# Delta rule: regrouping the block inverse's steps, both token tiles of a level together

### What does this kernel compute?

```
decay = exp(gc_i - gc_j)                       # lower triangle, gc = running sum of log decays
m     = strict_lower(beta * (k k^T) * decay)
u, w  = solve (I + m) x = [v * beta, k * beta * exp(gc)]
for each chunk:
    v_new = u - w @ state
    o     = (q * exp(gc)) @ state + (q k^T * decay, lower) @ v_new
    state = state * exp(gc_last) + k_decayed^T @ v_new
o = rms_norm(o) * norm_gain * silu(z)          # then o @ w_out
```

### Which lines change?

Only the order within the lists of PE, ACT and DVE is edited. No instruction is added or dropped.

- PE: within a level both tiles stand together. `decay_rows` of both tiles come first in a turn, `inv_T_64` of tile 1 moves from the head of the next turn to the end of its own, and `prod_64` of both tiles comes ahead of the second `read_state` and `out_second`.
- ACT: `out_squares` of group b - 1 moves from ahead of `decays_out(n, 1)` to behind the copies of `prod_32`. The copy of `prod_64` of tile 1 comes ahead of the split.
- DVE: `inv_T_64` of tile 1 comes ahead of `out_second` and the split instead of behind them. `query_keys` comes ahead of `right_side` and the inverse's steps, and `out_variances` moves from between the two `lows` to behind `out_first`.

```diff
--- before.py
+++ after.py
@@ -1245,44 +1245,44 @@
             def solve_first():
 
                 prod_32(0, 0)
+                prod_32(0, 1)
                 inv_32(0, 0)
-                prod_32(0, 1)
+                inv_32(0, 1)
+                inv_T_32(0, 0)
+                inv_T_32(0, 1)
                 prod_64(0, 0)
-                inv_T_32(0, 0)
-                inv_32(0, 1)
+                prod_64(0, 1)
                 inv_T_64(0, 0)
-                inv_T_32(0, 1)
-                prod_64(0, 1)
+                inv_T_64(0, 1)
 
             def delta(b):
 
                 n = b + 1
                 decay_rows(n, 0)
+                decay_rows(n, 1)
                 new_first(b)
-                inv_T_64(b, 1)
                 key_pairs(n, 0)
-                decay_rows(n, 1)
+                key_pairs(n, 1)
                 state_of(b)
-                key_pairs(n, 1)
                 prod_32(n, 0)
+                prod_32(n, 1)
                 read_state(b, 6, 8)
                 out_first(b)
                 inv_32(n, 0)
-                prod_32(n, 1)
+                inv_32(n, 1)
+                inv_T_32(n, 0)
+                inv_T_32(n, 1)
                 new_second(b)
                 prod_64(n, 0)
-                inv_T_32(n, 0)
+                prod_64(n, 1)
                 read_state(b, 2, 0)
-                inv_32(n, 1)
+                out_second(b)
                 inv_T_64(n, 0)
-                inv_T_32(n, 1)
-                out_second(b)
-                prod_64(n, 1)
+                inv_T_64(n, 1)
 
             def delta_last():
 
                 new_first(3)
-                inv_T_64(3, 1)
                 turn_gated(0)
                 turn_gated(1)
                 state_of(3)
@@ -1790,17 +1790,17 @@
                 n = b + 1
                 decays_out(n, 0)
                 new_out(b, 0)
-                if b:
-                    out_squares(b - 1, 0)
-                    out_squares(b - 1, 1)
                 decays_out(n, 1)
                 state_out(b)
                 prod_32(n, 0)
                 prod_32(n, 1)
+                if b:
+                    out_squares(b - 1, 0)
+                    out_squares(b - 1, 1)
                 new_out(b, 1)
                 prod_64(n, 0)
+                prod_64(n, 1)
                 split(FIRST["gdn_z"] + 8 + b)
-                prod_64(n, 1)
 
             def delta_last():
 
@@ -2769,38 +2769,38 @@
             def solve_first():
 
                 query_keys(0, 0)
+                query_keys(0, 1)
                 inv_32(0, 0)
-                query_keys(0, 1)
+                inv_32(0, 1)
                 inv_T_32(0, 0)
-                inv_32(0, 1)
+                inv_T_32(0, 1)
                 inv_T_64(0, 0)
-                inv_T_32(0, 1)
+                inv_T_64(0, 1)
                 z_gate(7)
 
             def delta(b):
 
                 n = b + 1
-                inv_T_64(b, 1)
                 lows(n, (0,))
+                lows(n, (1,))
+                query_keys(n, 0)
+                query_keys(n, 1)
+                right_side(b)
+                inv_32(n, 0)
+                inv_32(n, 1)
+                inv_T_32(n, 0)
+                inv_T_32(n, 1)
+                out_first(b)
                 if b:
                     out_variances(b - 1)
-                lows(n, (1,))
-                right_side(b)
-                inv_32(n, 0)
-                query_keys(n, 0)
-                query_keys(n, 1)
-                inv_T_32(n, 0)
-                out_first(b)
-                inv_32(n, 1)
                 read_scaled(b)
                 inv_T_64(n, 0)
-                inv_T_32(n, 1)
+                inv_T_64(n, 1)
                 out_second(b)
                 split(FIRST["gdn_z"] + 8 + b)
 
             def delta_last():
 
-                inv_T_64(3, 1)
                 out_variances(2)
                 right_side(3)
                 out_first(3)
```

### What did one profiled run look like?

How to read it: one execution, slowest core, us unless ns; L and a number is a source line. 1 busy time by engine, 2 the same in 40 slices (tenths; PEclk the granted TensorE clock), 3 DMA queues, 4 the chain that set the end, 5 groups by cost and what they waited for, 6 DMA issues and landing times.

```text
span 1360.9 us, 24444 instructions
## 1 busy us (share of the span) xinstructions
PE 1327.6 (98%) x9769; PEld 1231.9 (91%) x9782; DVE 928.4 (68%) x1455; ACT 683.0 (50%) x1067; POOL 97.3 (7%) x93
## 2 busy tenths in 40 slices
PE   8999999999999999999999999999999999999998
PEld 7999989988799999887899999899998887999997
DVE  6655567768665555687766666789997975666665
ACT  6444446556544444575544444567632544444443
POOL 1000000000000000130000000013201720000000
PEclk9999999999999999999999999999998999999999
DMA  7655544630355555323455555344431123655551
GB/s 267 240 187 186 186 166 170 227 114 1 108 201 187 187 186 186 135 94 110 140 202 186 186 187 185 134 156 155 159 121 64 63 79 138 217 186 185 185 185 63
DMA packets 30459, 214.87 MB, mean 158 GB/s; under 512 B 3632, under 2 KB 3760, under 8 KB 4912
## 3 DMA queue, kind: packets, MB, share of 16 engines
q1 hardware_dynamic: 29952, 212.23, 44.6%
q0 software_dynamic: 432, 1.57, 0.4%
HBM read 212.74 MB, written 1.05 MB: 157 GB/s over the span
## 4 chain that ended last, share of the span: by engine, by line
PE 87%; DVE 9%; ACT 2%; issue 1%; DMA 0%; SPq 0%; ACTq 0%
PE bank L490 77%; DVE w_lo L2034 2%; PE bank L757 2%; PE bank L505 1%; PE bank L805 1%; PE bank L774 1%; ACT w_hi L1342 1%; DVE arena L2619 1%; DVE par L2617 1%; PE bank L993 0%; DMA raw<-weights 0%; PE bank L1223 0%; DVE aT_lo L2252 0%; PE bank L544 0%; DVE stat L2435 0%
## 5 line engine op out<-in xcount | busy, mean ns | idle before, releaser
L2034 DVE TENSOR_TENSOR w_lo<-raw,w_hi 128x2048 fp32r<-128x2048 f32 x197 | 454.0, 2307 | 187.0 <-ACT w_hi L1342 186.8
L490 PE MATMUL bank<-aT_hi,w_hi 128*128 128x256 f32 x1728 | 491.2, 284 | 4.3 <-DVE aT_lo L2252 3.3
L490 PE MATMUL bank<-aT_lo,w_hi 128*128 128x256 f32 x1728 | 489.5, 283 | 0.0
L490 PE MATMUL bank<-aT_hi,w_lo 128*128 128x256 f32 x1728 | 489.4, 283 | 0.0
L1342 ACT ACTIVATE w_hi<-raw 128x2048 fp32r<-128x2048 f32 x199 | 380.2, 1912 | 103.8 <-PE bank L490 98.2
L490 PEld LDWEIGHTS bank<-aT_hi,w_hi 128*128 128x128 f32 x1728 | 332.0, 192 | 7.0 <-issue 4.2
L490 PEld LDWEIGHTS bank<-aT_lo,w_hi 128*128 128x128 f32 x1728 | 332.2, 192 | 1.5
L490 PEld LDWEIGHTS bank<-aT_hi,w_lo 128*128 128x128 f32 x1728 | 332.0, 192 | 0.0
L490 PE MATMUL bank<-w_hi,hT_hi 128*128 128x512 f32 (+1 forms) x432 | 165.4, 383 | 0.0
L490 PE MATMUL bank<-w_hi,hT_lo 128*128 128x512 f32 (+1 forms) x432 | 165.0, 382 | 0.0
L490 PE MATMUL bank<-w_lo,hT_hi 128*128 128x512 f32 (+1 forms) x432 | 164.5, 381 | 0.0
(11 more groups left out here) (360 smaller groups left out, 1345.7 us busy)
## 6 DMA issues: line engine op xcount, KB each, us to landing
raw<-weights SPq DMA_DIRECT2D x199, 1024.0 KB, 4.9
post_gain<-post_gains POOLq DMA_DIRECT2D x3, 512.0 KB, 4.0
residual<-x SPq DMA_DIRECT2D x2, 512.0 KB, 3.9
out<-residual SPq DMA_DIRECT2D x2, 512.0 KB, 2.6
par<-params SPq DMA_DIRECT2D x1, 809.0 KB, 10.6
con<-consts SPq DMA_DIRECT2D x1, 520.0 KB, 9.5
con<-consts SPq DMA_DIRECT2D x1, 64.0 KB, 4.1
par<-params SPq DMA_DIRECT2D x1, 28.0 KB, 3.9
```

The lines of the kernel that those rows point to most:

```text
L490: last = nc.tensor.matmul(to, lhsT, rhs, start=start and n == 0, stop=stop and n == 2)
L2034: nc.vector.tensor_tensor(w_lo[:, i % 3, :], raw[:, i % 3, :], w_hi[:, i % 3, :].bitcast(f32), ALU.subtract).then_inc(w_lo_done, 1)
```

### How long did it take before?

| | us |
|---|---|
| median of 3 runs | 1361.69 |
| lowest, highest | 1360.89, 1362.42 |
| the profiled execution: own time | 1362.73 |
| its span in the profile | 1360.9 |

### What did the forecast say?

It saw PE, DVE and POOL nearly full, so order decides which waits. Regrouping -0.6, stall +5.8, late gate +0.8 and clock +1.7 sum to +7.7 on 1361.69, giving 1369.4 us; range 1364.5 to 1372.5.

### Did it help?

About level: a run takes 0.43% more time than it did.

The changed kernel takes 1368.67 us (median of 5 runs, 1368.18 to 1369.52), the kernel before 1362.42 in the same job (5 runs, 1360.89 to 1363.35): a ratio of 1.0043, with a 95% interval from 1.0031 to 1.0054. It is slower by more than the 0.2% that the prediction set as its bound. The profiled execution took 1369.12 with a span of 1367.3, 6.4 longer than the span of before.

The account below looks back on a forecast made before the run.

Parts of the forecast that it names:

- Stall: Third turn: PE stands at prod_32 for POOL's assembly, delayed by the late gate; 5.8 us lost, 3.75 without the split's collision.
- A + 12.9: A is the start of the second turn; DVE's o_variance, which POOL's gate awaits, was counted 12.9 us after it.
- B + 6.35: B is the start of the third turn; POOL's gate, held by DVE's split, was to end 6.35 us after it.
- Wait in `delta_last`: In delta_last, PE's turn_gated(2) waits for the late gate of group 1; 0.8 us lost, bounds 0 and 2.
- Clock: PE's clock falls in the third turn's standstill and stays low for a while; 1.7 us lost, bounds 0 and 2.7.
- Regrouping: Both tiles' steps side by side on PE, in solve_first and the turns; 0.6 us won, bounds 0 and 1.3.
- PE's own places, which reordering keeps: Second turn: of its 15.00 us only a 0.51 wait could be won; the other 14.5 stay whatever the order.
- `solve_first`, priced at 0.3 won: In solve_first inv_T_64 of tile 1 is done earlier; some 0.6 at full clock, halved to 0.3 for the low clock.
- the clock did fall, and in `solve_first` it came back no sooner: Denies the rival of no fall in the stall, or clock back 3 us sooner in solve_first: 1367.7, chance 0.20.
- POOL was held by the split: Denies the rival that the split does not hold POOL: stall 3.75, late gate costs nothing, 1366.5, chance 0.09.
- the case without a stall: Rival: the gate is done in time and prod_32 finds its blocks ready; 1361.1, or 1359.4 with clock sooner, chance 0.08.
- The rival of a long low clock: Rival: the clock stays low long, half of 10 us instead of 1.7; 1372.7 and somewhat more, chance 0.07.

Follow-up runs that it names:

- e4_split_away: Changed kernel with the weights' splits on ACT and DVE moved: end of solve_first, of the first and of the third turn, none in the second; 1366.58 us.
- e7_apart: Kernel with group 0's gate behind group 3's assembly, plus on PE prod_32 and prod_64 of tile 1 set behind the first and second read_state; 1361.38 us.
- e1_gate_behind: Changed kernel with only POOL's list edited: the gate of group 0 stands behind the assembly for group 3 instead of ahead; 1361.41 us.
- e2_var_early: Changed kernel with out_variances back between the two lows on DVE and out_squares back ahead of the second decays_out on ACT; 1363.64 us.
- e6_clock_resized: Changed kernel with 5 and 1 unread 128x512 matmuls on PE around the first prod_32 of the third turn; 1367.09 us.

### Why was the prediction right, and which term was off?

The forecast was 1369.4 (+7.7); the median moved by 6.25 and the span by 6.4. The mechanism is the one predicted, and three of the four terms came close. Term by term, in the profiled execution:

- **Stall, 5.8 predicted, 6.44 measured.** `o_variance` came at A + 13.15 (1074.00, with A = 1060.85), predicted A + 12.9. The gate took 8.1 with its collision, predicted 6.2 + 2.05. The turn was shorter than thought (14.33 instead of 14.8) and `o_variance` came 0.25 later in it, so the gate ended at B + 7.0, not B + 6.35, and the stall grew: PE gains nothing by arriving earlier at a wait. That the split holds the gate, which the rows of before showed only for the assembly, is settled by 4.42 against 2.50 once the split is elsewhere. The rule of the Trainium skill (GPSIMD Engine Reference, Key points), that GpSimd contends with DVE instructions of two SBUF inputs, agrees with that pair.
- **Wait in `delta_last`, 0.8 predicted.** The wait is 1.28, and the stage's last part is 1.05 longer (10.78 from the last `new_first` to the next stage, 9.73 before).
- **Clock, 1.7 predicted, 1.63 measured** in this profile. The size is that of one execution: the low stretch lasted some 7 us here and 13 in the profile of `e4_split_away`, although PE was busy 2.00 of 2.00 for many windows there. What ends it stays open. The Trainium skill (TensorE: Matmul & The Clock Gate, Part 1) has activity release the clock; in that profile work without a gap had not done so for 11 us (1086 to 1097).
- **Regrouping, 0.6 won predicted (at most 1.3), 2.7 measured.** This is the term that failed: the changed kernel was 1.19 ahead at the third turn, and the third turn, without its stall (6.44) and its clock (1.63), took 13.02 where before it took 14.55, another 1.53. The step behind it is the sentence that 14.5 us are "PE's own places, which reordering keeps". They are not kept: 15.00 - 0.51 = 14.49 became 14.33 - 0.73 = 13.60 in the second turn. `e7_apart` gives back 0.59 of that 0.89 by setting the narrow steps apart; the rest was not taken apart. Two parts of the term were off as well. The wait for the second `lows`, priced at 0.3, is 0.73 in the second turn. `solve_first`, priced at 0.3 won, gave more: at `prod_32` of the first turn, where both kernels have done the same work on PE, the change is 0.88 ahead (1051.91 against 1052.79). The halving to 0.3 has no ground: the clock came back in the same window in both, so a step that is already done by then is worth its whole place at full clock, 0.60. How much of the 0.88 is the order stays open, since the clock there differs between executions: with the same lists up to that point the profile of `e1_gate_behind` reaches it at 1051.27.

The sum as measured is -2.7 + 6.44 + 1.63 + 1.05 = 6.4. Its first and last terms go from mark to mark, and at the fourth mark one `inv_T_64` (a place of 0.60) is done in the change and still to come in the kernel before; at equal work they are -3.3 and 1.65, with the same sum. The forecast lay 1.3 to 1.5 too high, nearly all of it by the regrouping (2.1 too little), with 0.6 of the stall and 0.25 of the last wait against it.

Of the rivals none came: the clock did fall, and in `solve_first` it came back no sooner (0.78 in the window of 1049 to 1050, 0.80 before); POOL was held by the split; and all five executions of the change lie within 1.4 us, far from the 1361.1 of the case without a stall. The rival of a long low clock did not occur in the profile of the change, but it did in that of `e4_split_away`.

So the regrouping itself is good, and it was undone by one passenger: a small DVE step that moved 6 us later because it stood between regrouped ones. With POOL's list adapted to it the change costs nothing (`e1_gate_behind`), and with the splits moved as well it gains 0.36%.

### What carries over to other kernels?

When a list is regrouped, look at the steps that are moved only because they stood between the others, and follow each to its consumer's place in the consumer's own list: here 1.5 us of reductions on DVE set the start of a gate of 6 to 8 us on POOL, and the gate stood ahead of what PE needed next. Order an in-order engine's list by who waits for it, so that what the bound engine needs next goes ahead of what is needed a stage later. Then look at which long operations of other engines fall on it at its new time.

### What was not expected of the hardware?

- Narrow steps and full-size products that alternate take PE longer than the same steps side by side. A lone `prod_32` took a place of 0.37 before, and a lone `inv_32` as much (1073.77 to 1074.14 there). The four 32-wide steps of `inv_32` and `inv_T_32` together take 1.04 in the change (1068.96 to 1070.00), 0.26 each, but its two `prod_32` of the first turn 0.76 (1051.91 to 1052.67), no less than two lone ones. Two `prod_64` take 1.07 together and 0.60 each apart. A full-size product takes 1.07 to 1.09 with narrow steps on both sides (`e7_apart`), and 0.96 to 0.99 with one on one side (1072.16 to 1073.12 to 1074.11 in the change).
- An operation of POOL on 128x8 elements, the root, took 3.68 beside the split in `e1_gate_behind` and 1.64 in the change, where no split lies on it: the loss of 2.04 is as large as that of an assembly's operation (3.15 against 1.10), though it has far fewer elements. The size comes from the split, not from POOL's operation. Wherever a POOL operation of this stage runs as DVE's split begins, in all ten traces, the split ends 2.14 or 2.15 after that operation's end. A POOL operation that follows at once ends some 0.15 before the split's end plus its own usual length: 1066.33 against 1065.38 + 1.10 in the kernel before, 1079.89 against 1078.40 + 1.64 in `e1_gate_behind`. So by these rows it makes next to no headway while the split goes on, and loses what was left of the split when it started.
- The clock fell after a wait of PE of only 1.87 in one execution of `e2_var_early`, though not after the same wait a turn earlier; and it fell with waits of 0.54 and 0.77 and unread matmuls in between in `e6_clock_resized`, while 0.24 and 0.48 in `e1_gate_behind` left it at 1.00.
